# First-level decays read from the logarithms; gates, silu's table and the gating norm's last pass moved ahead

## The diff under test

Four things are done. The pairwise level of the decays (blocks of two tokens) is no longer made by GpSimd: in such a block the difference is the second token's own logarithm, so the exponential reads `logf` itself, and the keys' factor is one, so the keys are copied. The gating chain's reciprocal and second scaling stand in the same step as the first, and the step saved is spent behind them. Twenty matmuls of the identity, whose result nobody reads, stand between the router's two tiles. The experts' gate factors are computed ahead of the first gated product, and a silu of one element stands behind the router's last exponential.

```diff
+        def keep_on(bank, n):
+            for _ in range(n):
+                pe.matmul(banks[bank][:, 0:P], ident[:, :], ident[:, :], start=True, stop=True)
...
             for tile in range(TILES):                      # router_pe
                 if tile:
+                    keep_on(3, 20)
                     yield from after_out_pe(l)
...
             def exponential(i):                            # hgrn_act
                 diff = (logf, logf_2)[i % 2]
-                act.wait_ge(*(yield hg_g, ("diff", l, i)))
-                act.activation(diff[:, :, :], diff[:, :, :], ACT.Exp).then_inc(*hg_a.did(("decays", l, i)))
+                if i == 1:
+                    act.wait_ge(*(yield hg_v, ("logf", l)))
+                else:
+                    act.wait_ge(*(yield hg_g, ("diff", l, i)))
+                act.activation(diff[:, :, :], (logf if i == 1 else diff)[:, :, :], ACT.Exp).then_inc(*hg_a.did(("decays", l, i)))
...
                 act.activation(e2, e2, ACT.Exp).then_inc(*route_a.did(("e2", tile)))      # router_act
+            act.activation(root_of_one[:, :], ident[:, 0:1], ACT.Silu)
...
-                dve.tensor_tensor(blocks(ke)[:, :, 0:half], blocks(k_t)[:, :, 0:half], blocks(diff)[:, :, 0:half],
-                                  ALU.mult).then_inc(*hg_v.did(("ke", l, i)))
+                if i == 1:
+                    dve.tensor_copy(blocks(ke)[:, :, 0:half], blocks(k_t)[:, :, 0:half]).then_inc(*hg_v.did(("ke", l, i)))
+                else:
+                    dve.tensor_tensor(blocks(ke)[:, :, 0:half], blocks(k_t)[:, :, 0:half], blocks(diff)[:, :, 0:half],
+                                      ALU.mult).then_inc(*hg_v.did(("ke", l, i)))
...
-            yield                                          # mixing_dve, ahead of the reciprocal
             dve.wait_ge(*(yield tm_a, ("root", l)))
             dve.reciprocal(rstd[:, :], rstd[:, :]).then_inc(*tm_v.did())
...
+            yield                                          # mixing_dve, behind the second scaling
             yield
...
                     split_lo(n0 + 3 * j + (4 if j or x_of else 3))                        # experts_dve
+                    if j == 0 and x_of == 0:
+                        yield from gates_dve()
                     for tile in range(TILES):
                         dve.wait_ge(silu_made, 2 * (GATED + x_of * FF_TURNS + j) + tile + 1)
...
-                    if j == 0 and x_of == 0:
-                        yield from gates_dve()
                     if x_of < EXPERTS - 1:
...
-            for i in range(1, len(BLOCKS)):                # hgrn_pool
+            for i in range(2, len(BLOCKS)):
...
-                pool.wait_ge(*(yield hg_v, ("ke", l, i - 2) if i > 2 else ("bc", l)))
+                if i == 2:
+                    pool.wait_ge(*(yield hg_v, ("bc", l)))
+                    pool.wait_ge(*(yield hg_a, ("decays", l, 1)))
+                else:
+                    pool.wait_ge(*(yield hg_v, ("ke", l, i - 2)))
```

## The program it belongs to

```python
def step(S, inp):                       # HGRN2, one chunk
    q_c, k_c, i_c, lf_c = inp
    b = jnp.cumsum(lf_c, axis=-2)
    o_inter = jnp.einsum('bhtk,bhkv->bhtv', q_c * jnp.exp(b), S)
    diff = b[:, :, :, None, :] - b[:, :, None, :, :]
    decay = jnp.where(causal, jnp.exp(jnp.where(causal, diff, 0.0)), 0.0)
    scores = jnp.einsum('bhtk,bhtsk,bhsk->bhts', q_c, decay, k_c)
    o_intra = jnp.einsum('bhts,bhsv->bhtv', scores, i_c)
...
u = jax.nn.gelu(zu)                     # spatial gating
v = layer_norm(jax.nn.gelu(zv), sg_ln_g, sg_ln_b)
mixed = jnp.einsum('gts,bnsgc->bntgc', ws, v) + sg_bs.T[None, None, :, :, None]
...
logits = (h @ router_w).astype(jnp.float32)
top_v, top_i = lax.top_k(logits, TOP_K)
probs = jax.nn.softmax(top_v, axis=-1)
gates = jnp.sum(jax.nn.one_hot(top_i, N_EXPERTS) * probs[..., None], axis=-2)
for e in range(N_EXPERTS):
    y = y + gates[..., e:e + 1] * (jax.nn.silu(h @ w1[e]) * (h @ w3[e])) @ w2[e]
```

## Baseline

| | |
|---|---|
| time, median of 3 runs | 2457.65 us (2457.55 to 2461.59) |
| the profiled execution | 2455.51 us, span 2454.1 us |
| TensorE busy | 2336.7 us (95%) |
| VectorE busy | 1886.2 us (77%) |
| ScalarE busy | 1412.2 us (58%) |
| GpSimd busy | 95.2 us (4%) |
| chain that ended last | PE 68%, DVE 20%, ACT 6%, DMA 4%, issue 2% |

### One profiled run, no edit

How to read it: one execution, slowest core, us unless ns; L and a number is a source line. 1 busy time by engine, 2 the same in 40 slices (tenths; PEclk the granted TensorE clock), 3 DMA queues, 4 the chain that set the end, 5 groups by cost and what they waited for, 6 DMA issues and landing times.

```text
span 2454.1 us, 27616 instructions
## 1 busy us (share of the span) xinstructions
PE 2336.7 (95%) x11240; PEld 1939.0 (79%) x11240; DVE 1886.2 (77%) x1907; ACT 1412.2 (58%) x1427; POOL 95.2 (4%) x114
## 2 busy tenths in 40 slices
PE   7999999999999999998899998989999999999997
PEld 6888787887887887887788878778778787777775
DVE  6767758667677767666775457779999999999997
ACT  5445654444444654443564436567777777777775
POOL 0000400000000310000100001000000000000000
PEclk9999999999999999999899998989999999999999
DMA  9665346766674544774436545469989999899994
GB/s 373 260 244 184 130 153 265 283 244 222 267 279 155 189 155 153 321 295 173 164 137 217 190 159 173 140 228 347 324 328 348 330 345 338 324 337 337 345 327 184
DMA packets 84769, 611.50 MB, mean 249 GB/s; under 512 B 9568, under 2 KB 9760, under 8 KB 14864
## 3 DMA queue, kind: packets, MB, share of 16 engines
q1 hardware_dynamic: 79488, 591.50, 65.4%
q0 software_dynamic: 5136, 17.92, 2.3%
HBM read 608.29 MB, written 1.10 MB: 248 GB/s over the span
## 4 chain that ended last, share of the span: by engine, by line
PE 68%; DVE 20%; ACT 6%; DMA 4%; issue 2%; POOL 0%; SPq 0%; DVEq 0%; ACTq 0%; POOLq 0%
PE bank L427 21%; PE bank L429 21%; PE bank L428 21%; DVE w_lo L1411 9%; DMA raw<-in_moe_up 4%; ACT w_hi L1028 3%; PE bank L458 1%; PE bank L912 1%; DVE hidden L2010 1%; PE bank L569 1%; DVE out_lo L1986 1%; DVE xt_lo L1484 1%; DVE ht_lo L2019 1%; PE bank L885 1%; DVE y L1768 0%
## 5 line engine op out<-in xcount | busy, mean ns | idle before, releaser
L1411 DVE TENSOR_TENSOR w_lo<-raw,w_hi 128x2048 fp32r<-128x2048 f32 x515 | 1177.6, 2293 | 309.5 <-ACT w_hi L1028 306.1
L1028 ACT ACTIVATE w_hi<-raw 128x2048 fp32r<-128x2048 f32 x515 | 982.7, 1912 | 287.3 <-PE bank L429 249.0
L427 PE MATMUL bank<-w_hi,xt_hi 128*128 128x512 f32 x1744 | 694.6, 398 | 9.7 <-DVE w_lo L1411 5.3
L429 PE MATMUL bank<-w_hi,xt_lo 128*128 128x512 f32 x1744 | 683.0, 392 | 0.0
L428 PE MATMUL bank<-w_lo,xt_hi 128*128 128x512 f32 x1744 | 682.2, 391 | 0.0
L427 PEld LDWEIGHTS bank<-w_hi,xt_hi 128*128 128x128 f32 x1744 | 329.8, 189 | 76.5 <-DVE xt_lo L1484 6.6
L429 PEld LDWEIGHTS bank<-w_hi,xt_lo 128*128 128x128 f32 x1744 | 328.9, 189 | 70.7
L428 PEld LDWEIGHTS bank<-w_lo,xt_hi 128*128 128x128 f32 x1744 | 329.7, 189 | 64.4
L427 PE MATMUL bank<-w_hi,ht_hi 128*128 128x512 f32 x792 | 310.3, 392 | 13.2 <-DVE ht_lo L1439 7.8
L429 PE MATMUL bank<-w_hi,ht_lo 128*128 128x512 f32 x792 | 308.8, 390 | 0.0
L428 PE MATMUL bank<-w_lo,ht_hi 128*128 128x512 f32 x792 | 308.3, 389 | 0.0
(11 more groups left out here) (330 smaller groups left out, 2249.4 us busy)
## 6 DMA issues: line engine op xcount, KB each, us to landing
raw<-in_moe_up SPq DMA_DIRECT2D x176, 1024.0 KB, 6.5
raw<-in_ffn_up SPq DMA_DIRECT2D x88, 1024.0 KB, 8.5
raw<-in_moe_down SPq DMA_DIRECT2D x88, 1024.0 KB, 6.9
raw<-in_mix_in SPq DMA_DIRECT2D x60, 1024.0 KB, 5.0
ada_w<-in_ada SPq DMA_DIRECT2D x32, 1536.0 KB, 6.5
raw<-in_ffn_down SPq DMA_DIRECT2D x44, 1024.0 KB, 6.5
raw<-in_dense_up SPq DMA_DIRECT2D x22, 1024.0 KB, 5.0
raw<-in_mix_out SPq DMA_DIRECT2D x16, 1024.0 KB, 5.1
```

The source lines that it names most:

```text
L427: pe.matmul(dst, hi_l, hi_r, start=start, stop=False, skip_group_check=skip)
L429: return pe.matmul(dst, lo_l, hi_r, start=False, stop=stop, skip_group_check=skip)
L1028: act.activation(hi_unit(n), raw_unit(n), ACT.Copy).then_inc(hi_made, 1)
L1411: dve.tensor_tensor(lo_unit(n), raw_unit(n), hi_unit(n).bitcast(F32), ALU.subtract).then_inc(lo_made, 1)
```

## Timing with the edit

About level: a run takes 0.43% less time than it did.

The changed kernel took 2449.37 us (median of 13 runs, 2442.22 to 2454.18) against 2458.82 us for the kernel before (13 runs, 2453.63 to 2465.95). The ratio is 0.9957 with a 95% interval of 0.9948 to 0.9965: about 10.5 us less by the ratio (9 to 13), or 9.5 by the two medians, where 16 were forecast and 2434 to 2448 us was the range. The profiled execution took 2449.15 us, span 2447.7 us; before, the span was 2454.1 us, which lies near the low end of that kernel's runs. So the two traces differ by 6.4 us only.

A forecast was written before the change was run, and what follows sets the result against it. TensorE, 95% busy, was taken to bound the kernel; mixers 11, router 2 and first expert 4 us sum to 17, of which 16 were kept, giving 2441.5 us, range 2434 to 2448.

The forecast's parts named there:

- The mixers: Both mixers: TensorE's two waits shrink or vanish and some clock is regained, 5.6 us per mixer, 11 us for both.
- The waits: In each mixer: 2.5 of 2.81 us go at the first level's keys, all 1.93 us at the gating's values.
- the clock: Each mixer: 1.2 us regained of 1.7 lost at clock 0.91; first expert: about 1 us of clock.
- Nothing behind a mixer gives it back: Behind each mixer: its 5.6 us gain is kept, since its weights stream far below what the experts' stage moves.
- The gates and silu's table: First expert: gates moved into VectorE's 3.21 us idle time cost nothing; gain 3 us, and about 1 us of clock.
- silu's table alone: First expert: the gates, moved into the idle time, use up what the table's 1.28 us would have given.
- the term of the twenty dummy matmuls: Router: dummies fill the wait before the second tile's logits; 2.5 us go if the clock holds, counted as 2 us.
- the forecast's own counter-case: Router clock stays low, dummies take twice as long, costing 4 us; mixers' splits delayed as much; 2463 us, slower chance 0.02.
- some tenths: Router: the delay, in tenths of a microsecond, that the dummies can cause to the transposes.

## Afterwards

### Why the prediction was right or wrong

**The main cause of the gain.** The kernel got 10.5 us faster (ratio 0.9957, 0.9948 to 0.9965) because TensorE's two waits in each mixer ended: 2.81 us for the first level's keys became 0.38, and 1.93 us for the gating's values became none, with the clock held at 1.00 in stretches that had been at 0.91. With the mixers' part alone, router and experts as before, the kernel took 2447.58 us, 10.1 us less by the ratio; the whole change took 2443.53 us on the same chip, 13.5 us less. The two edits in the mixer were not run apart; that both count is read from the two waits in the trace.

**The mixers were forecast at 5.6 us each, 11 in all: right in mechanism, a little low in size.** They gained 6.05 and 6.68 us. The waits are worth 4.4 us of each, as forecast; what is left, 1.7 and 2.3 us, is put down to the clock, where 1.2 us were forecast. Chance has a part in this size: in the trace with the old mixers and the new router, the mixers took 90.5 and 90.4 us, against 88.8 and 89.4 in the kernel before, with two falls of the clock in each mixer instead of one.

**"Nothing behind a mixer gives it back" was wrong by 1.5 us, and by up to 1.0 more.** From the first mixer's end to the second's head it took 485.4 to 485.5 us in all six traces with the new mixers, against 483.9 to 484.0 in the two with the old ones. In the changed kernel the feed-forward there stands at a clock of 0.96, with 3.4 us at half clock, where it was 1.00 before. In its first turn TensorE waits 2.1 us for the gated product in either kernel; before, the clock stayed up behind that wait, now some eight matmuls run 0.43 us apart instead of 0.23. Why the clock falls there only with the new mixers stays open. Between the second mixer and the router the six traces lost another 0.1 to 1.0 us.

**The gates and silu's table, moved ahead of the first gated product, were forecast at 4 us: right.** Without the dummies, the third gated product of the first expert came 49.39 us after the router's last residual sum, against 54.05 us before: 4.7 us. As forecast, silu's table alone gave little, 0.2 us at the first product, because the gates (2.86 us) now fill the idle time that the table left. The gates' own 2.86 us are in it, and 1.8 us beside them, where the forecast had 1 us for the clock. With the dummies left out, the kernel took 2442.49 us and the mixers' part alone 2447.58 us: 5.1 us by the medians and 3.7 by the ratios, in line, though their intervals overlap.

**The step that failed is the term of the twenty dummy matmuls between the router's two tiles, forecast as a gain of 2 us.** Over the runs it gained nothing: on one chip the whole change took 2443.53 us and the same without the dummies 2442.49 us (ratios 0.9945 and 0.9944). In the traces, its local part was mis-sized. The dummies should hold the clock, but it fell 0.75 us after they began and stayed at half for 3.5 us; without them it falls at about the same place, 1.9 us behind the start of the router's last residual sum against 1.7 with them. So the forecast's own counter-case, dummies at a low clock that take twice as long, came true for over half of their length. As matmul records they are forty, took 6.3 us and held the transposes back until 2.5 us after their data was ready, where some tenths were allowed for. The second tile's logits ended 1.6 us earlier, the clock was low again for the ranks and three quarters of the gather, and 0.9 us were left at the first gated product. The larger part was not thought of: forty more matmuls and their weight loads move everything behind them in TensorE's program. In all three traces with twenty dummies TensorE waited a second time, 4.0 to 4.3 us, at the start of the fifth expert, and then ran at half clock; from one expert's sum to the next that took 108.4 to 109.8 us, against 102.9 to 103.8 us in the three traces without dummies. With eighteen dummies the wait, 3.5 us, moved four matmuls further into the same expert; with five wide ones it left that expert and shorter ones came up in two others. With the dummies, gates and silu's table alone and the mixers as before, the kernel gained nothing at the end (2458.19 us, ratio 1.0003, 0.9992 to 1.0013), though its trace was 5.1 us ahead at the third turn of the first expert; the fifth expert took 5.5 us of that.

**What kind of wait it is.** It stands behind a branch, its place moves with the count of instructions, and TensorE waits for no other engine in it. In the kernel before, the profile counts 109 packets of instructions with 1.79 MB, 16.4 KB for each, so the program does arrive in pieces of fixed size. When they arrive is in the trace too. The wait of the changed kernel ends at 2023.02 us, and the DMA view of 2020.7 to 2020.8 has the start of one such packet, which took 0.95 us:

```profile
q8 instruction: 1, 0.02, 59.2%
```

So it had landed 1.3 us before TensorE went on. In the two other traces with twenty dummies the last packet had landed 1.4 us before the wait ended, in the one with eighteen 1.5 us, and at the two waits of the one with five wide dummies 1.5 and 1.4 us. The packet before it had started 4.6 us earlier and landed 1.5 us before TensorE went on behind the branch. With no dummies the two packets lie as far apart (4.9 us) and there is no second wait: as it seems, the first piece then held enough work to bridge the time. At the place of the wait the weight queue's packets filled 85% of the DMA engines' time over 6 us. That the wait is for such a piece fits every one of these times; which instructions a packet holds is not in the trace. The Trainium skill, "Runtime: NRT & Kernel Launch", section on instruction fetch mechanics, says that engines refill their instructions in 16 KiB blocks, prefetched in sequence, and that a taken branch outside the fetched window stalls. By that rule a wait of this sort belongs behind a branch that jumps far, and the trace agrees: 1.1 to 1.6 us of unnamed wait behind the branch into the turns of each of the seven experts after the first, before the change as after, each ending 1.5 to 1.7 us after an instruction packet landed. The same section calls the crossing of a block mostly hidden; here a cut right behind a branch cost 3.5 to 4.3 us in four traces.

**What stays open.** The shortfall against the forecast is 5.5 us. Up to the third turn of the first expert there is none in the traces: from the first mixer's mask on the changed kernel leads there by 15.8 us, as 12.7 us from the mixers and 5.5 us from router, gates and table stand against some 2.5 us given back behind the mixers. Of that lead 6.9 us go in the fifth expert. Over all runs the loss is less plain: run beside each other, the whole change and the change without dummies differ by 1.0 us, while their traces differ by 6.7 us. The traced execution of the repeated whole change, 2448.41 us, was the second slowest of six that began at 2440.35, so some executions may go without the wait; only the traced ones could tell. A single trace of the experts' stage is also uncertain by some 4 us: one and the same program from the router on took 871.65 and 875.75 us. And the router's and experts' part gained nothing with the old mixers, but 4.1 us with the new ones (2443.53 against 2447.58 us); the intervals leave room for no difference between the two. So the wait and its place are shown, and how much of it reaches the median is not.

**The range.** Its upper end was 2448 us, and the median missed it by 1.4 us. It allowed for each term of the sum to be smaller, and for none of them to cost something 440 us behind the place of the edit. Part of the miss is chance all the same: the same kernel, measured again for the experiments, took 2443.53 us, ratio 0.9945 instead of 0.9957, which lies inside the range.

### What to carry to other kernels

A chain that TensorE waits for in a fixed interleaving is worth its whole wait when it is moved ahead, and some clock besides: here 4.4 us of waits in a mixer gave 6.0 to 6.7 us. Dummy matmuls that should hold the clock are to be counted by their measured length, against the time at which the awaited data is ready, and by the clock in them and behind them; here it fell 0.75 us after they began, they took 6.3 us, and 0.9 us were left. In a program with branches each added instruction also moves the places at which the program is fetched, so such an edit is judged by the waits behind the later branches, and with a variant of another count beside it.

### What the runs showed of the hardware

- Twenty full fp32 matmuls of 128 columns are forty records. They start 0.11 us apart at a granted clock of 1.00, like the sixteen records of a mixer's mixing matmuls (1.95 us together), and 0.21 us apart at 0.50; with 3.5 us at half clock the forty took 6.3 us. The wide form, ten records of 512 columns, starts 0.43 and 0.85 us apart and took 6.2 us.
- A wait without a named releaser moved by exactly four matmul records when four were taken out 440 us ahead of it. At each such wait, in all eight traces, a packet of 16 KB on the instruction queue had landed 1.3 to 1.7 us before TensorE went on.
- The clock's dips move. Two stretches of 3.4 us at half clock went away, one in each mixer, and one of 3.4 us, which cost 1.5 us, appeared in a feed-forward whose own instructions and waits were unchanged.
